# An order of its own for the first tile of an eight-core decoder layer, and another steady order

## The diff under test

Tile 0 and parts of tile 1 get tables of their own (PE0, ACT0, DVE0, POOL0; a name with + belongs to tile 1; a number behind @ is the PSUM bank). In them, tile 0's convolutions stand before its projections and its attention; attention of tiles 0 and 1 and projections of tile 1 stand among the dn phases; eight of tile 1's convolutions stand before the first ma. The casts of md, wo, up and dn have places in POOL0; before, they stood at fixed steps. The first casts are issued in another order. Fragments of tile 1 that are not in these tables and would stand before 0 are put just before 0. The steady tables have many small shifts, two of their lines being shown.

```diff
...
-xT.0.0=-383.27 xT.0.1=-382.79 xT.0.2=-382.3 xT.0.3=-379.12 xT.1.0=-367.77 xT.1.1=-367.29 xT.1.2=-366.8 xT.1.3=-363.83 q.0=-360.6 q.1=-358.35
...
-dw.6.0=278.33 dw.6.1=282.04 dw.7.0=288.83 dw.7.1=291.32 y2.0=296.45 y2.1=297.37 y2.2=303.76 y2.3=307.29
+xT.0.0=-383.42 xT.0.1=-382.94 xT.0.2=-382.42 xT.0.3=-379.27 xT.1.0=-369.25 xT.1.1=-368.05 xT.1.2=-367.56 xT.1.3=-364.57 q.0=-360.15 q.1=-357.9
...
+dw.5.1=268.44 dw.6.0=278.11 dw.6.1=281.82 dw.7.0=288.61 dw.7.1=291.1 y2.0=295.91 y2.1=297.18 y2.2=305.95 y2.3=309.03
...
+    "PE0": """
+bias=-273.27 cvP.0@0=-226.03 cvP.1@1=-223.93 cvP.2@2=-221.83 cvP.3@3=-219.73 cvP.4@7=-217.64 cvP.5@4=-215.54 cvN.0@5=-213.45 cvN.1@6=-213.16
...
+cvP.11@1=-201.2 z.0@2=-199.12 cvN.6@3=-197.06 cvN.7@7=-196.77 z.1@5=-196.49 z.2@4=-194.44 z.3@6=-192.39 q.0@7=-190.31 q.1@5=-188.22 q.2@4=-186.12
++xT.0.0@6=-184.02 +xT.0.1@7=-183.45 +xT.0.2@5=-182.88 +xT.0.3@4=-182.31 q.3@6=-181.74 k@7=-179.64 v.0@5=-177.57 v.1@4=-176.48 at.0.0@6=-173.17
+at.0.1@7=-173 at.0.2@5=-172.87 at.0.3@4=-172.73 at.1.0@6=-171.58 at.1.1@7=-170.35 dn.0.0.0=-169 dn.1.0.0=-168.61 at.0.4@5=-168 dn.0.1.0=-167.03
...
++at.1.1@5=-100.63 dn.0.22.0=-98.84 dn.1.18.0=-98.54 +at.0.4@7=-97.9 dn.2.0.0=-97.32 dn.1.19.0=-96.12 dn.2.1.0=-95.29 +at.0.5@6=-93.99 +at.1.2@6=-90.09
...
+dn.3.19.0=-39.84 dn.2.22.0=-39 ada.3=-35.27 +at.2.7@7=-33.2 dn.3.22.0=-32.91 +cvP.0@0=-32.6 +cvP.1@2=-28.12 +cvP.2@1=-25.67 ada.4=-23.59 +cvP.3@7=-21.5
++cvP.4@3=-19.4 +cvN.0@0=-17.32 +cvN.1@2=-17.03 +cvP.5@1=-14.33 +cvN.2@5=-12.25 +cvN.3@6=-11.96 +cvP.6@7=-11.34 ada.5=-9.25 +cvP.7@3=-7.17
...
+    "POOL0": """
...
+dn.3.3.0=-72.24 dn.2.20.0=-44.54 dn.3.17.0=-43.04 dn.2.21.0=-40.5 dn.3.20.0=-36.73 dn.3.21.0=-34.47 adal.5=-24.63 cs.md0=-21.93 cs.md1=-20.13
++cvS.0=-19.89 +cvS.1=-18.76 cs.md2=-15.89 +cvS.2=-14.58 +cvS.3=-13.45 cs.md3=-10.58 cs.wo0=-9.68 cs.wo1=-8.78 +cvS.4=-7.32 +cvS.5=-6.2 cs.up0=-3.32
+cs.up1=-1.52 +cvS.6=-0.22 cs.up2=3.78 cs.up3=7.79 cs.up4=9.59 cs.up5=15.29 cs.up6=23.12 cs.up7=57.4 cs.up8=59.2 cs.up9=74.61 cs.up10=80.63
+cs.dn00=85.58 cs.dn01=95.14 cs.dn10=99.52 cs.dn11=128.1 cs.dn20=135.19 cs.dn21=139.32 cs.dn30=140.22 cs.dn31=144.56
...
-    if k == "cs":
-        i = CASTS.index(f[1])
-        return dn0 - 50.0 + 8.0 * i if i < 6 else dn0 + 55.0 + 14.0 * (i - 6) if i < 17 else 45.0 + 11.0 * (i - 17)
...
+    if k in ("ada", "adal", "cs", "bias"):
+        name = ".".join(str(x) for x in f)
+        return first[name] if k in ("adal", "cs") else PLACES["PE0"][name]
+    if f[1] == 0 and k not in ("pr", "po", "var", "y") and _key(f)[0] in first:
+        return first[_key(f)[0]]
...
-    if t == 0 and k in ("at", "es", "den", "hal"):
-
-        return at[name] + _T0
-    return t * PERIOD + at[name]
+    if t == 1 and "+" + name in first:
+        return first["+" + name]
+    p = t * PERIOD + at[name]
+
+    return p / 1000.0 if t == 1 and p < 0 else p
...
-                return (bad or free[i] + 0.6 > p, max(since, p), last[i])
+                return (bad, free[i] + 0.6 > p, max(since, p), last[i])
...
+            if st[1] < 2 and not two:
+
+                i = BANKS.get("+" * st[1] + _key(st)[0], [i])[0]
...
-            cast(["q", "kvg", "dq", "dk", "dv", "z"])
+            cast(["dq", "dk", "dv", "z", "q", "kvg"])
...
```

More of the change, by code:

```diff
@@ new lines @@
+at.0.7=-313.1 at.2.3=-312.61 at.3.0=-312.06 at.3.1=-311.49 at.1.6=-306.46 at.1.7=-302.52 at.2.4=-302.36 at.2.5=-301.85 at.3.2=-300.93 at.3.3=-300.06
+at.2.6=-299.76 cvP.0=-258.36 cvP.1=-256.01 cvP.2=-251.67 cvP.3=-247.33 cvP.4=-242.99 cvP.5=-241.23 cvP.6=-239.48 cvN.0=-234.34 cvN.1=-234.11
+cvN.2=-230.68 cvN.3=-230.45 cvN.4=-230.22 cvP.7=-229.6 cvN.5=-228.35 cvP.8=-227.67 cvP.9=-222.48 cvN.6=-221.48 cvP.10=-220.47 cvN.7=-219.8
+cvP.11=-215.03 z.0=-213.68 z.1=-210.8 z.2=-207.85 at.2.7=-205.55 at.3.4=-205.31 z.3=-205.06 at.3.5=-204.8 at.3.6=-201.42 at.3.7=-200.78
@@ new lines @@
+dn.0.0.0=-198.47 dn.1.0.0=-197.54 dn.0.1.0=-197.26 dn.1.1.0=-196.19 dn.0.2.0=-184.59 dn.1.2.0=-182.03 dn.0.4.0=-168.99 dn.0.5.0=-168.07
+dn.0.6.0=-167.12 dn.0.7.0=-163.11 dn.1.4.0=-157.43 dn.1.5.0=-153.55 dn.1.6.0=-151.48 dn.0.8.0=-149.17 dn.1.7.0=-148.7 dn.0.9.0=-146.63 dn.1.8.0=-146.38
+dn.0.10.0=-144.05 dn.1.9.0=-143.58 dn.1.10.0=-141.5 dn.0.11.0=-141.01 dn.1.11.0=-138.93 dn.0.12.0=-136.43 dn.1.12.0=-136.36 dn.0.13.0=-134.05
+dn.0.14.0=-131.97 dn.1.13.0=-131.5 dn.0.15.0=-129.43 dn.1.14.0=-129.18 dn.0.16.0=-126.85 dn.1.15.0=-126.6 dn.0.17.0=-126.33 dn.1.16.0=-122.44
@@ new lines @@
+dn.0.18.0=-120.34 dn.0.19.0=-118.25 dn.1.17.0=-113.91 dn.1.18.0=-110 dn.0.22.0=-108.88 dn.1.19.0=-105.85 dn.2.0.0=-105.15 dn.2.1.0=-99.41
+dn.1.22.0=-96.85 dn.3.0.0=-92.65 dn.3.1.0=-90.55 dn.2.2.0=-82.34 dn.3.2.0=-79.41 dn.2.4.0=-67.03 dn.2.5.0=-65.03 dn.3.4.0=-64.79 dn.2.6.0=-62.78
+dn.3.5.0=-62.32 dn.2.7.0=-60.3 dn.3.6.0=-60.06 dn.2.8.0=-57.81 dn.3.7.0=-57.34 dn.2.9.0=-55.33 dn.3.8.0=-54.99 dn.2.10.0=-53.66 dn.3.9.0=-53.19
+dn.2.11.0=-52.02 dn.3.10.0=-49.28 dn.2.12.0=-48.77 dn.3.11.0=-46.53 dn.2.13.0=-45.89 dn.3.12.0=-38.41 dn.2.14.0=-37.9 dn.3.13.0=-36.88 dn.2.15.0=-34.13
@@ new lines @@
+dn.3.14.0=-33.88 dn.2.16.0=-32.74 dn.3.15.0=-32.49 dn.2.17.0=-32.22 dn.3.16.0=-29.62 dn.2.18.0=-26.38 dn.2.19.0=-23.1 dn.3.17.0=-13 dn.3.18.0=-9.3
+dn.2.22.0=-9.03 dn.3.19.0=-6.87 ma.0=1.45 dn.3.22.0=4.44 ma.1=6.18 ma.2=9.28 ma.3=12.49 ma.4=16.02 ma.5=18.63 ma.6=21.52 ma.7=23.85 md.0=24.81
+md.1=27.42 md.2=30.03 md.3=34.86 md.4=35.18 md.5=36.39 md.6=45.62 md.7=49.96 wo.0=56.85 wo.1=60.77 wo.2=68.54 wo.3=73.35 pnT.0=97.64 pnT.1=98.8
+pnT.2=100.29 pnT.3=100.82 pnT.4=101.36 pnT.5=101.95 pnT.6=102.43 pnT.7=102.97 up.0.0=105.4 up.0.1=107.22 up.1.0=109.48 up.1.1=111.75 up.2.0=113.56
@@ new lines @@
+up.2.1=115.38 up.3.0=117.2 up.3.1=119.01 up.4.0=120.83 up.4.1=122.64 up.5.0=128.68 up.5.1=130.08 up.6.0=132.17 up.6.1=134.37 up.7.0=136.44
+up.7.1=138.25 up.8.0=140.9 up.8.1=142.61 up.9.0=145.17 up.9.1=147.73 up.10.0=150.29 up.10.1=152.85 up.11.0=154.93 up.11.1=157.74 up.12.0=159.81
+up.12.1=162.37 up.13.0=164.93 up.13.1=167.54 up.14.0=169.35 up.14.1=172.46 up.15.0=173.53 up.15.1=176.07 up.16.0=177.88 up.16.1=179.97 up.17.0=181.79
+up.17.1=183.87 up.18.0=185.94 up.18.1=189.32 up.19.0=191.12 up.19.1=192.39 up.20.0=195.94 up.20.1=197.86 up.21.0=199.54 up.21.1=201.5 dw.0.0=206.6
@@ L326 @@
-ge.21=206.81 dw.0.1=212.69 dw.2.1=223.98 dw.4.1=259.85 dw.6.1=284.69 p2.0=297.99 p2.1=299.99 p2.2=304.87 p2.3=308.4
+xA.0=-488.45 xA.1=-487.09 xB.0=-485.85 xT.0.0=-382.67 xT.0.2=-381.77 xA.2=-372.79 xA.3=-372.67 xB.2=-371.42 xT.1.0=-368.15 xT.1.2=-366.45 q.0=-358.25
+q.1=-356 q.2=-353.52 q.3=-351.05 k=-348.52 v.0=-346 v.1=-345.22 g=-340.61 at.0.0=-339.36 at.0.1=-337.42 at.0.2=-335.67 at.0.3=-333.82 es.0=-332.65
+at.0.5=-330.13 at.1.0=-326.41 at.1.1=-324.4 at.1.2=-321.5 at.1.3=-319 es.1=-317.79 at.0.7=-315.45 at.2.0=-313.82 at.1.5=-312.53 at.2.1=-310.74
@@ new lines @@
+at.2.2=-308.21 at.2.3=-306.41 es.2=-305.23 at.1.7=-301.54 at.2.5=-300.98 at.3.0=-299.26 at.3.1=-298.05 at.3.2=-294.81 at.3.3=-293.07 es.3=-291.83
+cvP.0=-255.84 cvP.1=-253.57 cvP.2=-249.23 cvP.3=-244.89 cvP.4=-241.42 cvP.5=-239.66 cvS.0=-239.42 cvS.1=-237.08 cvS.2=-236.49 cvS.3=-236.43
+cvS.4=-236.08 cvS.5=-235.45 cvP.6=-233.71 cvP.7=-228 cvP.8=-225.21 cvS.6=-224.28 cvS.7=-223.66 cvP.9=-219.84 cvP.10=-217.74 cvS.8=-217.03 cvS.9=-216.13
+cvP.11=-212.56 z.0=-210.52 cvS.10=-209.05 cvS.11=-208.42 at.2.7=-205.1 at.3.5=-203.82 z.1=-203.52 z.2=-202.37 z.3=-200.35 at.3.7=-200.3
@@ new lines @@
+dn.0.0.0=-197.96 dn.1.0.0=-196.72 dn.0.1.0=-187.79 dn.1.1.0=-185.72 dn.0.1.1=-184.9 dn.1.1.1=-183.95 dn.0.6.0=-165.16 dn.1.6.0=-150.41 dn.0.8.0=-147.43
+dn.0.8.1=-146.81 dn.1.8.0=-144.66 dn.1.8.1=-144.03 dn.0.10.0=-141.8 dn.1.10.0=-139.65 dn.0.12.0=-135.79 dn.0.12.1=-134.54 dn.1.12.0=-132.33
+dn.1.12.1=-131.7 dn.0.14.0=-131.07 dn.1.14.0=-128.69 dn.0.16.0=-125.77 dn.1.16.0=-121.38 dn.0.20.0=-117.19 dn.0.19.0=-117.01 dn.0.22.0=-106.03
+dn.1.19.0=-103.8 dn.1.20.0=-103.17 dn.2.0.0=-100.86 dn.1.22.0=-95.16 dn.3.0.0=-91.49 dn.2.1.0=-86.31 dn.2.1.1=-85.82 dn.3.1.0=-84.24 dn.3.1.1=-82.02
@@ new lines @@
+dn.2.6.0=-61.91 dn.3.6.0=-59.45 dn.2.8.0=-56.96 dn.2.8.1=-56.5 dn.3.8.0=-54.36 dn.2.10.0=-53.19 dn.3.8.1=-52.37 dn.2.12.0=-46.53 dn.2.12.1=-45.91
+dn.3.10.0=-45.26 dn.3.12.0=-37.91 dn.3.12.1=-37.28 dn.2.14.0=-36.65 dn.3.14.0=-33.28 dn.2.16.0=-31.41 dn.3.16.0=-29.04 dn.2.20.0=-19.23
+dn.2.19.0=-16.08 dn.2.22.0=-8.44 dn.3.20.0=-4.1 dn.3.19.0=-2.73 ma.0=3.19 dn.3.22.0=5.47 ma.1=8.41 ma.2=10.43 ma.3=13.96 ma.4=17.49 ma.5=20.1
+ma.6=22.71 ma.7=24.4 md.0=27.16 md.1=29.74 md.2=31.73 md.3=34.4 md.4=37.5 md.5=38.71 md.6=47.94 md.7=52.28 pw.0=62.13 pw.1=64.42 pnA.0=70.09 pw.2=72.82
@@ new lines @@
+pnB.0=74.84 pnA.1=79.09 pnA.2=84.35 pw.3=88.21 pnB.2=91.76 pnA.3=94.91 pnT.0=100.8 pnT.2=101.6 pnT.4=102.39 pnT.6=103.18 up.0.0=110.71 up.0.1=111.59
+up.1.0=113.16 up.1.1=115.18 up.2.0=115.62 up.2.1=117.42 ge.0=119.47 ge.1=122.06 ge.2=123.88 up.3.0=126.03 up.3.1=126.92 up.4.0=129.16 ge.3=130.5
```

(89 more changed lines are left out.)

136 lines of the change are left out of this document (38 added, 98 removed).

## The program it belongs to

```python
mod = silu(c) @ ada_w + ada_b
sh1, sc1, g1, sh2, sc2, g2 = split(mod, 6)
u = rms_norm(h, norm_mix_pre) * (1 + sc1) + sh1
proj = u @ w_in             # q, k, v | DeltaNet q, k, v | z | beta, a | gate_a, gate_d
y_attn = sliding_window_gqa(...)      # window 128, 8 query heads, 2 key heads, sinks, bias
y_dn = gated_deltanet(...)  # causal conv 4, SiLU, l2 norm, chunked delta rule, norm, SiLU(z)
merged = sigmoid(gate_a) * (y_attn @ w_attn_branch) + sigmoid(gate_d) * (y_dn @ w_dn_branch)
h = h + g1 * rms_norm(merged @ w_out, norm_mix_post)
u = rms_norm(h, norm_ffn_pre) * (1 + sc2) + sh2
gate, val = split(causal_depthwise_conv(u @ w_up, ffn_conv_w), 2)
h = h + g2 * rms_norm((gelu(gate) * val) @ w_down, norm_ffn_post)
```

## Baseline

| | before |
|---|---|
| time, median of 3 runs | 2641.96 us (2641.1 to 2644.36) |
| the profiled execution's own time | 2641.33 us |
| its span, slowest core | 2639.7 us |
| spans of the eight cores | 2633.5 to 2639.7 us |
| busy share of TensorE, VectorE, ScalarE, GpSimd | 85%, 61%, 55%, 48% |
| granted TensorE clock, slices 1 to 6 of 40 | 0.7, 0.6, 0.7, 0.6, 0.6, 0.6 |
| mean busy share of the DMA engines, the same slices | 0.9 or more in each |

### Its profile

One profiled execution on the slowest core, in us unless ns is written; L12 is line 12 of the kernel. 1 busy time (PEld: TensorE's weight loads), 2 busy tenths in 40 slices (PEclk: granted clock), 3 DMA queues, 4 the chain that ended last, 5 costly groups with the idle time before them and its releaser, 6 DMA issues.

```text
span 2639.7 us, 48156 instructions; the slowest of 8 cores (2633.5 to 2639.7 us)
## 1 busy us (share of the span) xinstructions
...
## 2 busy tenths in 40 slices
...
GB/s 134 156 178 126 146 121 158 181 116 107 141 194 88 122 82 198 124 112 120 180 132 117 101 121 165 138 120 82 199 124 115 116 129 191 81 109 143 124 145 87
DMA packets 133095, 351.27 MB, mean 133 GB/s; under 512 B 17731, under 2 KB 84460, under 8 KB 114412
## 3 DMA queue, kind: packets, MB, share of 16 engines
...
...
## 4 chain that ended last, share of the span: by engine, by line
PE 68%; DVE 13%; issue 8%; ACT 4%; DMA 3%; POOL 3%; another core or an unknown queue 2%; DVEq 1%; POOLq 0%; SPq 0%; ACTq 0%
PE ps L988 37%; PE ps L1241 9%; PE ps L1217 3%; DVE rA L1679 2%; DVE cst L1683 2%; PE ps L1204 2%; PE ps L1190 2%; DVE rN L1649 2%; PE ps L1028 2%; DMA rH<-ada_w 2%; PE ps L1140 1%; PE ps L1136 1%; PE ps L1126 1%; PE ps L970 1%
## 5 line engine op out<-in xcount | busy, mean ns | idle before, releaser
L988 PE MATMUL ps<-uT,wr 128*128 128x512 bf16 x4786 | 1118.4, 382 | 32.7 <-DMA wr<-wsc_dq 11.9
L988 PEld LDWEIGHTS ps<-uT,wr 128*128 128x128 bf16 x4928 | 472.2, 98 | 548.7 <-issue 43.7
L1241 PE MATMUL ps<-rH,wr 128*128 128x512 bf16 x1350 | 326.0, 394 | 10.3 <-DVE rA L1679 4.7
L2035 POOL TENSOR_TENSOR rF<-rF 128x511 f32<-128x511 f32 x176 | 224.0, 1273 | 133.5 <-DVE rF L1823 122.6
L1649 DVE SCALAR_TENSOR_TENSOR rN<-ps,vec,rN 128x509 f32<-128x509 f32 (+2 forms) x288 | 214.3, 748 | 91.0 <-ACT hdn L1366 70.2
L2027 POOL TENSOR_TENSOR rH<-rF 128x512 bf16<-128x512 f32 x176 | 223.3, 1273 | 21.3 <-POOL rF L2035 0.7
L1999 POOL TENSOR_TENSOR rN<-rN,half 128x4 f32<-128x4 f32 x32 | 32.9, 1028 | 396.1 <-DVE rN L1774 396.1
L1241 PEld LDWEIGHTS ps<-rH,wr 128*128 128x128 bf16 x1408 | 137.8, 101 | 163.1 <-issue 27.9
L2021 POOL TENSOR_TENSOR xh<-xh,rH 128x1024 f32<-128x1024 f32 x64 | 150.5, 2353 | 75.6 <-DVE rH L1807 44.9
L1388 ACT ACTIVATE rA<-rA,cst 128x256 bf16<-128x256 f32 (+1 forms) x256 | 125.9, 493 | 84.0 <-DVE cst L1685 78.7
L2009 POOL TENSOR_TENSOR rH<-rH 128x512 bf16<-128x512 f32 x64 | 74.0, 1156 | 196.1 <-DVE rH L1790 196.1
(11 more groups left out here) (228 smaller groups left out, 4056.1 us busy)
## 6 DMA issues: line engine op xcount, KB each, us to landing
...
```

Of the source, the lines that this page charges most:

```text
L988: i = mm(out=p, lhsT=wu[:, kc, c0:c0 + 128], rhs=uT[t % 2][:, kc, :], start=kc == 0, stop=kc == KC - 1)
L1241: i = mm(out=p, lhsT=wd[:, f, (oc % 2) * 128:(oc % 2) * 128 + 128], rhs=hidT[:, fc, :], start=fc == 0, stop=fc == NPAIR - 1)
L2035: tt(out=acc, in0=acc, in1=fft[pr % 2][:, 1:T], op=ALU.add).then_inc(*G_up.up("v"))
```

## Forecast, written ahead of the run

The prediction took latency before the steady periods (cast waits, then attention and two DeltaNet pairs nearly in series), not TensorE, as the bound. It summed 2642 - 65 + 2 = 2579 us, 8 times in 10 between 2552 and 2616.

## On the chip

Run time went up by 1.1%.

The changed kernel takes 2670.8 us (median, 2669.13 to 2672.26), the kernel before in the same comparison 2641.53 us: the ratio is 1.0109, 95% interval 1.0091 to 1.0126, so the change makes it slower by 29 us. The spans of its cores are 2658.6 to 2667.5 us.

The account below looks back on a forecast made before the run.

Parts of the forecast that it names:

- I expect them in time, with a few waits.: Up casts, now behind tile 0's DeltaNet among the merge and first feed-forward, were expected in time; no loss was counted.
- The forecast's way to the slower side: Late casts delay the first feed-forward by 65 us, steady order loses 1.5 us in seven periods: 2654 us; slower 0.07.
- Some 35 us ahead of DeltaNet.: Before tile 0's first DeltaNet pair: dq cast early, convolutions near 90 us, attention off the way; some 35 us saved.
- Some 30 us within it.: In tile 0's DeltaNet rounds: attention and tile 1's projections laid in, second pair started earlier; some 30 us saved.
- a reserve: Idle time from tile 0's projection to merge, about 309 - 165 = 144 us; a little less than half, 65 us, should go.
- Nothing for the steady periods, 2 us for a later tail: After the prologue: no gain or loss counted in the steady periods, and 2 us added for a later tail.
- 2579 us in all: Forecast time of the whole kernel: 2642 less 65 us before the steady periods, plus 2 us for the tail.

## Afterwards

### Why the prediction was wrong

The main cause of the slowdown is the place of the casts of the md, wo and up weights. In the changed kernel they were issued from 351.9 to 508.5 us, while the DMA engines had stood at a share of 0.32 and 0.50 from 200 to 397 us. GpSimd, which issues them, was held at the issue (it stood idle ahead of it with no semaphore to wait for), and its arithmetic came late. The first period, from the first merge to the second, grew from 297.8 to 351.5 us. With these casts alone moved up into tile 0's DeltaNet it fell to 281.0 us and the kernel took 2628.46 us, not 2670.8.

The gain ahead of DeltaNet that was to outweigh any such loss did not come, for a second hold of the same kind. With only two modulation loads and the ma casts moved behind tile 0's convolutions, and the other casts left late, the first period stayed at 347.6 us, but the first merge came some 52 us earlier than before the change and the kernel took 2626.64 us. So either repair alone takes away more than the 29 us of the slowdown.

Step by step:

- **"I expect them in time, with a few waits."** The forecast let the up casts come behind tile 0's DeltaNet and counted nothing for it. This step failed. It asked when cast weights would land; for that it was nearly right, as TensorE waited only 9.67 us for an md weight ahead of the first up projection. What it left out is that GpSimd issues the casts and also does the sums of the merge and the norms. It was held 72.8 us at issuing up casts after the first merge, and those sums came behind: ScalarE waited 30.33 us for one of them, and TensorE 11.81 us for ScalarE. The stretch from first merge to first up projection lost 46.1 us, the rest of the first period, with the feed-forward, only 7.6. The forecast's way to the slower side, late casts that cost 65 us in the first feed-forward, had the cause, but not the place.
- **"Some 35 us ahead of DeltaNet."** The forecast had the convolutions start near 90 us and DeltaNet 35 us earlier. It was 0.4 us. The convolutions' matmuls began at 97.28 us, near the 90 forecast, but ScalarE's first step waited until 139.76 us: GpSimd stood 22.40 and 29.17 us at a modulation load and an ma cast that its order puts ahead of the boundary terms. With these loads and casts behind the convolutions, GpSimd was held 0.4 us at them, that step came at 100.95 us, DeltaNet at 153.24 and the first merge at 347.1. In the kernel before, the same loads and casts also stood ahead of the boundary terms, and there GpSimd was not held at them: the first boundary terms were done by 93 us. The first casts had another order there: the q casts went out early, and the software queue moved 8880 small packets, 1.60 MB, from 40 to 60 us, while in the changed kernel they came behind the others, with 7208 packets, 1.08 MB, from 100 to 120 us. So the change that casts dq to z first probably brought this hold with it; it was not run apart.
- **"Some 30 us within it."** From first DeltaNet step to first merge the kernel before took 201.1 us, the changed one 189.3: 11.8 us of the 30. The direction was right, the size was not. Idle time of the engines was taken as a reserve of which a bit less than half would go; the rows of busy time could not say how much. The reserve itself was 132 us and not 144: TensorE is busy for 176.9 us from 89.59 to 398.75 us, while the 165 us that were taken off are those of a shorter stretch, 100 to 397 us.
- **Nothing for the steady periods, 2 us for a later tail.** Mis-sized: behind the second merge the changed kernel gained 13.7 us. With only the new steady tables in the kernel before, it took 2626.21 us, ratio 0.9941 (0.9923 to 0.9959); some 5 us of that gain lie ahead of the first merge, as tile 0 followed these tables there.
- **2579 us in all.** With the casts moved up, the early loads behind the convolutions and the last modulation load ahead of the up casts, the kernel took 2596.77 us, ratio 0.9805 (0.9782 to 0.9829). That this is near the forecast is in part luck, as the gain had other terms: the first merge came 27.6 us earlier than before the change, not 65, and the first period was 16.0 us shorter, for which the forecast had nothing.

The rival that the bytes of the casts set the time in any order looked right at first: casts moved up, loads moved back and both together gave 2628, 2627 and 2631 us, with the second merge at 694.5 to 696.7 us each time. It fell with the last move: the second merge came at 653.0 us with the same bytes. What had held it in the two kernels with early casts was one modulation load behind the up casts, for which TensorE waited 19.22 and 34.08 us; in the kernel with late casts it was the long first period. That the three agreed was chance.

What the 46.1 us are made of can be followed in the trace. TensorE's largest waits from first merge to first up projection are 17.1, 11.8, 9.6 and 9.1 us for ScalarE or VectorE, and 9.67 us for the md weight. The four lead back to GpSimd: the chain that ended last runs through five holds at issues, 82.3 us together, and not through the md weight. What slower loads on the full DMA engines would have cost if GpSimd had not been held stays open, as no run has late casts without holds.
